# Layer 0 of a two-layer diffusion backbone: another order of the input projection, with the convolution and 16 of 40 modulation pieces placed in it

### What does this kernel compute?

```python
m = jnp.split((silu(c) @ ada_w[layer] + ada_b[layer]), 6, axis=-1)   # both layers, also for c_ctx: 1024 x 6144 each
h = modulate(rmsnorm(x, nw[0]), m[0], m[1])
nq, nk, nv, dq, dk, dv, dz, dg = split_cols(h @ w_in, EV_SIZES)      # 1024 x (7*512 + 16)
o_a = neighbourhood_attention(nq, nk, nv, kc, vc, rpb)
qkv = silu(conv_centred(concatenate([dq, dk, dv]), conv_w))          # 5 taps, 1536 channels
q, k = l2norm(q) * DK ** -0.5, l2norm(k)                             # DeltaNet inputs
y = concatenate([o_a, delta_gate_norm(gated_delta(q, k, v, ...), dz)]) @ w_out
```

### Which lines change?

The chunks are taken in the order given by `ORDER`: the six with convolved channels first, then keys, values, queries and the output gate. Each pair of channel groups is convolved by VectorE while the next chunk is multiplied; ScalarE applies SiLU, GpSimd squares the first eight groups and TensorE sums them with the `eighth` constant at four positions of the projection. The norm factors are finished in the projection's block. 16 of the 40 pieces run at eight positions of the projection, two at each, their loads issued a position ahead; 24 stay in attention, 8 in 10 jobs. One ring buffer of the projection, the convolution's input and its output have other places in the arena, and the output now lies on the input.

```diff
-        n_group_jobs = 6
-        ada_slots_at = {n_group_jobs * n + d: [KD * n + s for s in ss]
-                        for n in range(len(GROUPS) - 1) for d, ss in enumerate(((0, 1), (2, 3), (4, 5), (6,), (7,)))}
+        IN_SLOTS = {p: (2 * i, 2 * i + 1) for i, p in enumerate((1, 2, 3, 4, 7, 8, 9, 10))}
+        IN_STAGE, IN_TURN = {5: 1, 11: 2}, {6: 1, 12: 2}
+        IN_LOADS = {p: (2 * i + 3, 2 * i + 4) for i, p in enumerate((1, 2, 3, 4, 7, 8, 9, 10))}
+        n_group_jobs = 10
         def ada_pe_beside(pe, it):
...
+            if n < 3 and d < KD:
+                ada_slot(pe, KD * (n + 2) + d)
...
+        ORDER = (6, 7, 8, 9, 10, 11, 2, 3, 4, 5, 0, 1, 12, 13)
...
             def _(sp):
                 ada_load_bias(sp, 1)
-                for c in range(NWR, WCH):
-                    sp.wait_ge(s_pj, made[c - NWR])
-                    load_in(sp, c)
                 for m in range(3):
                     ada_load_slot(sp, m)
+                for p in range(WCH - NWR):
+                    for m in IN_LOADS.get(p, ()):
+                        ada_load_slot(sp, m)
+                    sp.wait_ge(s_pj, made[p])
+                    load_in(sp, p + NWR)
...
+                for c in range(8):
+                    pool.wait_ge(s_si, c + 1)
...
+                    pool.tensor_tensor(sq[:, c % 2, :], FX[:, c, :], FX[:, c, :], ALU.mult).then_inc(s_sq, 1)
...
                     if m == 0:
-                        pe.wait_ge(s_il, c + 1)
+                        if 3 <= p < 7:
+                            sums(p - 3)
+                        elif p == 10:
+                            turn_sums()
+                        for n in IN_SLOTS.get(p, ()):
+                            ada_slot(pe, n)
+                        if p in IN_TURN:
+                            ada_turn(pe, IN_TURN[p])
+                        pe.wait_ge(s_il, p + 1)
...
+                def convolve_pair(q):
+                    halves = lambda v: v.rearrange("p (s n) -> p s n", s=2)
+                    dve.wait_ge(s_pad, 2)
+                    dve.wait_ge(s_pe_a, q + 1)
+                    dve.wait_ge(s_pe_v, q + 1)
+                    if q:
+                        dve.wait_ge(s_si, 2 * q)
+                    for k in range(TAPS):
+                        for m in range(2):
+                            c, a = 2 * q + m, halves(conv_tmp[:, m, :])
+                            if k == 0:
+                                dve.tensor_scalar(a, CX[:, c, :, 0:256], DNCONV(0, c), None, ALU.mult).then_inc(s_cd, 1)
+                            else:
+                                dve.wait_ge(s_cd, 10 * q + 2 * (k - 1) + m + 1)
+                                dve.scalar_tensor_tensor(a, CX[:, c, :, k:k + 256], DNCONV(k, c), a, ALU.mult, ALU.add).then_inc(s_cd, 1)
...
+                    evacuate(dve, 1, s_pe_v, p)
+                    if p < PAIRS:
+                        convolve_pair(p)
+                    split(p + 2)
...
-                  mask_and_convolve, gates_act, lambda act: (gates_end(act), conv_act(act)),
-                  lambda dve, j: (gates_dve(dve, j), conv_dve(dve, 40 * j // 32, 40 * (j + 1) // 32), ada_dve_beside(dve, j)), bias_ready=(s_ncol, 4),
-                  dve_after=squares, pe_after=sums, pe_beside=ada_pe_beside, sp_beside=ada_sp_beside)
+                  mask_bias, gates_act, gates_end,
+                  lambda dve, j: (gates_dve(dve, j), ada_dve_beside(dve, j)), bias_ready=(s_ncol, 4),
+                  pe_beside=ada_pe_beside, sp_beside=ada_sp_beside)
```

More of the change, by code:

```diff
@@ L243, in ada_cols, with ada_close_group @@
                 dve.tensor_tensor(stage[:, :], stage[:, :], anorm[:, :], ALU.mult).then_inc(s_mg, 1)
-        n_group_jobs = 6
-        ada_slots_at = {n_group_jobs * n + d: [KD * n + s for s in ss]
-                        for n in range(len(GROUPS) - 1) for d, ss in enumerate(((0, 1), (2, 3), (4, 5), (6,), (7,)))}
+        def ada_close_group(sp, n):
+            ada_store_gates(sp, n)
+            if n + 1 < len(GROUPS):
+                sp.wait_ge(s_ast, n + 1)
+                ada_load_bias(sp, n + 1)
+        IN_SLOTS = {p: (2 * i, 2 * i + 1) for i, p in enumerate((1, 2, 3, 4, 7, 8, 9, 10))}
+        IN_STAGE, IN_TURN = {5: 1, 11: 2}, {6: 1, 12: 2}
+        IN_LOADS = {p: (2 * i + 3, 2 * i + 4) for i, p in enumerate((1, 2, 3, 4, 7, 8, 9, 10))}
+        n_group_jobs = 10
         def ada_pe_beside(pe, it):
-            for m in ada_slots_at.get(it, ()):
-                ada_slot(pe, m)
             n, d = divmod(it, n_group_jobs)
-            if d == n_group_jobs - 1 and n + 1 < len(GROUPS):
-                ada_turn(pe, n + 1)
+            if n < 3 and d < KD:
+                ada_slot(pe, KD * (n + 2) + d)
+            elif n < 3 and d == n_group_jobs - 1:
+                ada_turn(pe, n + 3)
         def ada_dve_beside(dve, it):
             n, d = divmod(it, n_group_jobs)
[L258 to L262, removed]
+            if n < 3 and d == n_group_jobs - 2:
+                ada_stage_rows(dve, n + 3)
+            elif n < 3 and d == n_group_jobs - 1:
+                ada_cols(dve, n + 3)
         def ada_sp_beside(sp):
-            for m in range(3, n_deferred):
+            for m in range(19, n_deferred):
                 ada_load_slot(sp, m)
@@ L268, in ada_sp_beside @@
                 if k == KD - 1:
[L269 to L272, removed]
+                    ada_close_group(sp, n + 1)
             ada_store_gates(sp, len(GROUPS) - 1)
@@ L277, in build, with load_in @@
         NWR, WCH = 3, 14
-        WR = [cut(16384 + i * 4096, KD, 256) for i in range(NWR)]
-        WRH = [cut(18432 + i * 4096, KD, 256) for i in range(NWR)]
+        ORDER = (6, 7, 8, 9, 10, 11, 2, 3, 4, 5, 0, 1, 12, 13)
+        WR = [cut(a, KD, 256) for a in (20576, 24672, 8192)]
+        WRH = [cut(a + 2048, KD, 256) for a in (20576, 24672, 8192)]
         wg = sb_split("gate_weights", KD * 16, [P, KD, 16])
         s_wg = sem("gate_w")
-        def load_in(sp, c):
-            sp.dma_start(WR[c % NWR], WIN[:, :, c * 256:c * 256 + 256]).then_inc(s_wi0[c % NWR], 16)
+        def load_in(sp, p):
+            c = ORDER[p]
+            sp.dma_start(WR[p % NWR], WIN[:, :, c * 256:c * 256 + 256]).then_inc(s_wi0[p % NWR], 16)
         xn0 = G[:, 0:4, :]
@@ L310, in _ @@
                         ada_load_bias(sp, 0)
-                for c in range(NWR):
-                    load_in(sp, c)
+                for p in range(NWR):
+                    if p == 2:
+                        sp.wait_ge(s_au, KD)
+                    load_in(sp, p)
                 sp.dma_start(wg[:, :, :], WIN[:, :, 3584:3600]).then_inc(s_wg, 16)
@@ L548, in build @@
         nqT, nkT, V, zT = cut(0, 4, NTOK), cut(2048, 4, NTOK), cut(4096, T, 512), cut(6144, 4, NTOK)
-        CX = cut(8192, 12, 2, 260)
+        CX = cut(14336, 12, 2, 260)
+        FX = cut(14336, 12, 520)[:, :, 0:NTOK]
+        conv_tmp, sq = cut(12288, 2, NTOK), cut(13312, 2, NTOK)
+        RL = small[:, 64:96]
         natb = cut(23136, 2, 8, 256)
@@ L556, in build @@
             ("in_product", "in_copied_act", "in_copied_dve", "nat_bias_in", "in_w_high", "in_w_low"))
-        in_jobs = [(c, m) for c in range(WCH) for m in range(4 if c in (4, 5) else 2)]
-        made = [sum(cc <= c for cc, _ in in_jobs) for c in range(WCH)]
+        s_pad = sem("conv_pads")
+        in_jobs = [(p, m) for p in range(WCH) for m in range(4 if ORDER[p] in (4, 5) else 2)]
+        made = [sum(pp <= p for pp, _ in in_jobs) for p in range(WCH)]
+        PAIRS = 6
+        s_cd, s_si, s_sq, s_ssp, s_srow, s_stu, s_sse, s_rl = (sem(f"dn_{x}") for x in
+            ("convolved", "conv_silu", "squares", "norm_sums", "norm_rows", "norm_rows_turned", "norm_sums_eps", "rnorm"))
         with nc.Block() as block:
@@ L564, in _ @@
                 ada_load_bias(sp, 1)
-                for c in range(NWR, WCH):
-                    sp.wait_ge(s_pj, made[c - NWR])
-                    load_in(sp, c)
                 for m in range(3):
                     ada_load_slot(sp, m)
+                for p in range(WCH - NWR):
[3 more added lines that the diff above has]
+                    load_in(sp, p + NWR)
+                    if p == 6:
+                        ada_close_group(sp, 1)
@@ L571, in _ @@
+                ada_close_group(sp, 2)
             @block.gpsimd
             def _(pool):
-                pool.memset(CX[:, :, :, 0:2], 0.0)
-                pool.memset(CX[:, :, :, 258:260], 0.0)
+                link = linker(pool, "pool")
+                pool.memset(CX[:, :, :, 0:2], 0.0).then_inc(s_pad, 1)
+                pool.memset(CX[:, :, :, 258:260], 0.0).then_inc(s_pad, 1)
+                for c in range(8):
+                    pool.wait_ge(s_si, c + 1)
+                    if c >= 2:
+                        pool.wait_ge(s_ssp, c - 1)
+                    pool.tensor_tensor(sq[:, c % 2, :], FX[:, c, :], FX[:, c, :], ALU.mult).then_inc(s_sq, 1)
@@ L576, in _, with sums @@
+                pool.wait_ge(s_sse, 1)
```

(85 more changed lines are left out.)

### What does the profiler show before the change?

How to read it: one execution, slowest core, us unless ns; L and a number is a source line. 1 busy time by engine, 2 the same in 40 slices (tenths; PEclk the granted TensorE clock), 3 DMA queues, 4 the chain that set the end, 5 groups by cost and what they waited for, 6 DMA issues and landing times. The chain is left out here.

```text
span 2394.3 us, 27900 instructions
## 1 busy us (share of the span) xinstructions
PE 2184.8 (91%) x11070; PEld 1758.0 (73%) x11070; DVE 1442.0 (60%) x1425; ACT 1127.2 (47%) x1255; POOL 262.1 (11%) x247
## 2 busy tenths in 40 slices
PE   4998797899789999998998689999999999999994
PEld 2885245799768888888646578887878787887883
DVE  3222644534663223235285668888888888888884
ACT  3221223222153222235043557777777777777773
POOL 0001900322410000000072100000000000000001
PEclk8999798999889999999978789999999999999997
DMA  6234772000025633223000479999999999999994
GB/s 251 89 104 161 277 286 71 16 1 1 19 88 194 206 111 103 91 88 106 19 1 1 177 278 377 376 374 375 370 367 374 367 371 363 367 373 366 372 377 167
DMA packets 246377, 507.17 MB, mean 212 GB/s; under 512 B 11998, under 2 KB 80791, under 8 KB 239847
## 3 DMA queue, kind: packets, MB, share of 16 engines
q1 hardware_dynamic: 242791, 491.17, 57.2%
q0 software_dynamic: 3456, 14.16, 1.6%
HBM read 485.34 MB, written 19.96 MB: 211 GB/s over the span
## 5 line engine op out<-in xcount | busy, mean ns | idle before, releaser
L134 DVE TENSOR_TENSOR arena_r<-arena,arena_r 128x2048 fp32r<-128x2048 f32 (+2 forms) x456 | 927.8, 2049 | 339.5 <-ACT arena_r L130 338.5
L130 ACT ACTIVATE arena_r<-arena 128x2048 fp32r<-128x2048 f32 (+2 forms) x456 | 778.3, 1721 | 325.3 <-DMA arena<-in_moe_w 239.5
L2334 PE MATMUL bank<-arena_r,gate_rows_r 128*128 128x512 f32 x896 | 351.5, 392 | 0.0
L139 PE MATMUL bank<-hT_r,arena_r 128*128 128x512 f32 (+2 forms) x688 | 260.5, 379 | 15.3 <-DVE arena_r L134 12.6
L2332 PE MATMUL bank<-arena_r,arena_r 128*128 128x512 f32 x672 | 267.3, 398 | 0.0
L2333 PE MATMUL bank<-arena_r,arena_r 128*128 128x512 f32 x672 | 261.8, 390 | 0.0
L140 PE MATMUL bank<-catT_r,arena_r 128*128 128x512 f32 (+2 forms) x688 | 259.8, 378 | 0.0
L141 PE MATMUL bank<-hT_r,arena_r 128*128 128x512 f32 (+2 forms) x688 | 259.6, 377 | 0.0
L2334 PEld LDWEIGHTS bank<-arena_r,gate_rows_r 128*128 128x128 f32 x896 | 169.6, 189 | 36.5
L2363 PE MATMUL bank<-arena_r,hT_r 128*128 128x512 f32 x448 | 178.3, 398 | 12.8 <-DVE catT_r L2456 12.7
L2365 PE MATMUL bank<-arena_r,catT_r 128*128 128x512 f32 x448 | 174.7, 390 | 0.0
(11 more groups left out here) (375 smaller groups left out, 3224.6 us busy)
## 6 DMA issues: line engine op xcount, KB each, us to landing
arena<-in_moe_w SPq DMA_DIRECT2D x336, 1024.0 KB, 6.1
gate_rows<-in_ada_w SPq DMA_DIRECT2D x40, 1024.0 KB, 7.5
arena<-in_ffn_w SPq DMA_DIRECT2D x44, 512.0 KB, 5.2
arena<-in_ev_w_in SPq DMA_DIRECT2D x14, 1024.0 KB, 5.4
arena<-in_ffn_w SPq DMA_DIRECT2D x11, 1024.0 KB, 4.9
arena<-in_od_w_in SPq DMA_DIRECT2D x9, 1024.0 KB, 6.4
arena<-in_ada_w SPq DMA_DIRECT2D x8, 1024.0 KB, 17.3
expert_rows_in<-ada_bias_rows SPq DMA_DIRECT2D x8, 1024.0 KB, 7.2
```

Of the source, the lines that this page charges most:

```text
L130: return act.activation(rounded(hi), v, ACT.Copy)
L134: return dve.tensor_tensor(rounded(v), v, rounded(hi).bitcast(F32), ALU.subtract)
L139: pe.matmul(acc, xh_, wh_, start=start, stop=False)
L2334: mm = pe.matmul(out_bank, lo, wh[:, k, :], start=False, stop=(kk == KD - 1))
```

### How long did it take before?

| what | value |
|---|---|
| median of 3 runs | 2392.77 us (2385.5 to 2394.69) |
| profiled execution | 2396.09 us, span 2394.3 us |
| TensorE busy in the span | 2184.8 us (91%) |
| VectorE, ScalarE, GpSimd busy | 1442.0, 1127.2, 262.1 us |
| input projection with gates, 57.6 to 218.5 us | TensorE busy 160.90 of 160.90 us |
| attention, 218.5 to about 382 us | TensorE busy 59.18 of the first 81.50 us, 67.38 of the next 72.00 us |
| waits of TensorE's loads and products for modulation pieces | 37.1 and 25.0 us |

### What happened to the run time?

The edit saved 1.2% of the run time.

The changed kernel takes 2363.11 us (median of 4 runs, 2357.0 to 2366.46) against 2390.61 us for 4 runs of the kernel before (2385.5 to 2394.69). The ratio is 0.9883, 95% interval 0.9852 to 0.9915: faster by 28 us, between 20 and 35. The kernel before varied more in a later series: 17 runs, median 2394.89 us, 2384.95 to 2408.28. The two profiled executions, 2396.09 and 2360.34 us, lie 35.8 us apart, more than the medians: the one of the kernel before was slower than all four of its runs.

The account below looks back on a forecast made before the run. TensorE was taken to bound the projection and attention's later jobs, piece transfers attention's first part. Projection +26, attention -45 and work behind it -19 gave -38 us, so 2355 us, 8 times in 10 between 2338 and 2374.

Parts of the forecast that it names:

- The projection gets 26 us longer: Projection, all on TensorE: 16 pieces 17 us, norm sums about 7, two turns 1 to 2, together +26 us.
- the 8 forecast: VectorE in the projection: convolving a pair takes 8 us, 8 operations of 0.87 us and two shorter, hidden behind TensorE.
- Attention loses 45 us: Attention, without 16 pieces, to the end of its last job: 114 to 119 us against 164, -45 us.
- 164 to at most 119: Attention to the end of its last job: 164 us before, 114 to 119 us forecast after.
- its first 16 jobs then transfer about 13.5 MB, 48 us at 285 GB/s: Attention's first half: transfers, bias included, set the pace, 13.5 MB at 285 GB/s giving 48 us.
- The second half, forecast with 62 us: Attention's last 16 jobs: 3.13 us each at full clock, with 10 pieces and turns 62 us.
- The rival of the forecast: Attention keeps low clock and time, chunks' low parts are delayed: 2412 us; slower by over 0.5% got 0.02.
- The work behind attention, -19 us: From last job's end (382 us) to spreading of norm factors (403 us): nearly all goes, -19 us.
- the -38 forecast: Whole kernel: +26 projection, -45 attention, -19 behind attention, together -38 us, so 2355 us.
- the first two terms: Projection +26 us and attention -45 us in the forecast's sum.

### Why was the prediction right, and which step missed?

The forecast was 2355 us, 38 us less than the 2392.77 us then known of the kernel before, in a range of 2338 to 2374; 2363.11 us was measured, 28 us less than the kernel before in the same series. The main cause of the gain is that modulation pieces and the convolution's follow-up work left places where TensorE waited for places where it did not. Moving the 16 pieces alone, with the convolution left in attention, brought the kernel from 2394.89 to 2372.85 us; moving the convolution, SiLUs, squares and sums alone brought 2376.4 us. The two savings add up to 40 us, and both together brought 28 us, or 32 against this 2394.89; the 95% intervals (16 to 28, 10 to 22 and, for both, 20 to 35 us) are too wide to tell whether that is less than the sum. In the traces it is less: up to DeltaNet's first products the pieces alone saved 27.1 us, the convolution's work alone 18.8, both 35.9. The 10 us between them are missing in attention. The convolution's leaving shortened it by 8.0 us while 40 pieces ran there (161.7 to 153.7; TensorE's own waits for pieces fell from 25.0 to 19.5 us), but with 24 pieces attention lasts 121.2 us without the convolution and 118.1 with it, TensorE being at half clock for 29.6 us in the first of these two executions and for 19.5 in the second.

- **The projection gets 26 us longer: right.** 27.1 us measured. Eight visits of two pieces at 1.86 us, four of norm sums at 1.8 and the turns make 23.6; of the other 3.5 us, 2.7 show as busy time of the projection's own 576 largest products, whose mean rose from 394-396 to 397-404 ns; what lengthens them is open. VectorE's convolution hid behind TensorE, as forecast: 6.2 us for a pair instead of the 8 forecast, and in the stretch looked at it had waited 4 us for a product before.
- **Attention loses 45 us: right in kind, 4.5 us too much.** It went from 161.7 to 121.2 us, where 164 to at most 119 was forecast. With the pieces' transfers cut to almost nothing the kernel before needed 131.4 us there, so transfers cost it 30.3 us; the changed kernel became 3.0 us shorter by the same cut. So 27 of the 40.5 us are transfer waits and the clock lost with them. The other 13 us are about the 16 pieces' own products, which the projection now pays. An unloaded VectorE is not the reason, as the 118.1 us with the convolution in place show.
- **The step that failed: "its first 16 jobs then transfer about 13.5 MB, 48 us at 285 GB/s".** They took 57.5 us, and the sum of bytes over rate, which this step takes for their time, hardly set that: with the pieces' transfers cut they took 54.5. TensorE itself was the longer term, and the forecast put nothing for a low clock in this half. It ran at the lower of its two levels, 1.2 GHz, for 29.6 us (granted clock 0.51 for 11.8 us and 0.53 for 17.8). That costs about 14 us, an estimate from a piece's 1.87 us there against 1.0 at full clock. Each stretch followed a gap: 5.4 us for a piece whose transfer shared the DMA engines with the 2 MB attention bias (3.0 us were left of it with the pieces cut and the bias not), and 1.9 us for a copy held up by two table loads of ScalarE. With the logarithm that causes the loads replaced by a copy, the second stretch nearly went and attention took 114.9 us. That this gap must bring such a stretch is not shown: with the pieces alone moved, the same gap was followed by 3.8 us at full clock, and a stretch of 7.2 us came only behind a further gap. The second half, forecast with 62 us, was right: 59.6 us of jobs, 4.1 of end. The rival of the forecast, by which attention keeps its low clock and its time, was half right: the clock of its first part stayed low (0.76 before, 0.73 after), the time did not.
- **The work behind attention, -19 us: right.** The gap between the last product and the spreading of the norm factors fell from 21.0 to 1.1 us. It stayed at 19.8 us with only the pieces moved and was 1.1 us with only the convolution's work moved. Not foreseen: the spreading itself took 9.96 us at clock 0.73 before and 7.38 at 1.00 after, and with what follows 2.6 us were won.
- **The sum.** By the stages of the profiled pair it is +27.1 - 40.5 - 19.9 - 2.6 = -35.9 us. That it comes so close to the -38 forecast is partly luck: 5.6 us too much gain in the first two terms stand against 3.5 us not foreseen in the others. The medians differ by 27.5 us, 10 less than forecast. Executions of one kernel differed by 9 to 23 us within their series. Some of that arises behind this part: from DeltaNet's first products to the end the profiled pair took 1974.2 and 1974.3 us, but the kernel with only the pieces moved 1977.0 and the one with only the convolution's work moved 1980.2, though nothing was changed there.

The Trainium skill, on the page "TensorE: Matmul & The Clock Gate", section "What's actually happening", says that the clock is either half or full and that idling throttles it. The trace of the changed kernel agrees: after the two gaps the stretches have 0.51 and 0.53 of full speed, and the second half of attention, without a gap, has 1.00.

### What carries over to other kernels?

Moving work from one stage to another pays even when the same engine does it in both, if in the old place it brought waits with it and in the new one its transfers fit beside products: here 27 of attention's 40.5 us were waits and the clock behind them. Work that only runs after the last job of a stage costs its full latency, whichever engine does it; here 19.9 us went when it moved. When a stage's clock is below 1.00, look for the gap just before the fall and for what released it, even a short one. Here it was once a transfer and once two table loads of ScalarE. Then take the gap away and measure, since a like gap in another kernel did not bring the clock down by itself.

### What was not expected of the hardware?

- A gap of 1.9 us was followed by 17.8 us at clock 0.53, though TensorE was busy for all of them; by the estimate above the stretch cost some 8 us, four times the gap. The same gap in the kernel with only the pieces moved was followed by 3.8 us at full clock, and one of 2.5 us in the kernel before, with its transfers cut, by some 3 us at 0.50. In the same stage a gap of 1.0 us was followed by some 3 us of slow products with the logarithm taken out, and by none with the transfers and the bias taken out as well.
- A table load of ScalarE takes 1.28 us, and a logarithm between exponentials made two. The Trainium skill, on the page "ScalarE: Activation LUTs", section "What ACT_TABLE_LOAD costs", gives about 1283 ns for the load; the trace agrees, with 1.28.
- With GpSimd adding the mask (four operations in 9.86 us, when the bias was set to zero instead of loaded), VectorE's scaling of 128x256 took 1.9 us, against 0.35 without it. The Trainium skill, on the page "GPSIMD Engine Reference", section "Key points", says that GpSimd shares its SBUF interfaces with VectorE; the trace agrees, with these two times. In the changed kernel the mask comes after its bias has landed, inside the first stretch at half clock. There the same scaling took 2.26 us, and no wait of TensorE for VectorE shows.
